# First-layer weights staged in fp32 and converted on the engines, and the first MLP group handed over inside SBUF, in a two-layer decoder trunk

### What is the reference?

```python
def mixer(h, ...):
    proj = jnp.einsum('bld,de->ble', h, w_in_l)     # 1024 -> 2816 columns
    # q, k, v: window attention (128) with sinks and partial rotary
    # q, f, i, g: HGRN2 gated recurrence, RMS norm, output gate
    ...

def trunk(x, ...):
    for l in range(DEPTH):                          # 2 layers
        h = rms_norm(x, attn_norm[l])
        mix, nk, nv, ns = mixer(h, ...)
        x = x + jnp.einsum('ble,ed->bld', mix, w_o[l])
        h = rms_norm(x, mlp_norm[l])
        u = jnp.square(jax.nn.relu(jnp.einsum('bld,df->blf', h, w_up[l])))   # 1024 -> 4096
        x = x + jnp.einsum('blf,fd->bld', u, w_down[l])                      # 4096 -> 1024
    return rms_norm(x, final_norm), ...
```

### What was edited?

Layer 0's w_in now comes in twelve fp32 halves through SyncE's queue into five staging buffers (three in xacc, two in the ring wd). ScalarE converts the even halves to bf16 in w_in_sb, VectorE the odd ones; half i + 5 is issued once half i is converted. GpSimd issues w_o once half 8 has landed, and the first MLP weights once half 10 has. For the three tiles of the first MLP group and the last of the second, VectorE writes the scaled input into hTm itself, and SyncE copies X into xacc; their store to hp, load of hTm and load of xacc fall away. The positions of UP in the list still follow a count of 9 steps after a tile is ready.

```diff
         groups.append(mixed[o:o + n])
         o += n
     assert o == len(mixed)
+    for gi, grp in enumerate(groups):
+        for slot, t in enumerate(grp):
+            t['direct'] = slot if gi == 0 or gi == 1 and slot >= len(groups[0]) else None
 
     ready = set()
     later_ready = []
...
             add('HT', t, half=half, fb=t['h'][half])
             yield
         for gi in range(4):
+            if not t['k']:
+                for i in {0: (0, 1, 2, 3), 1: (4, 5), 2: (6, 7), 3: (8, 9)}[gi]:
+                    add('WC', None, i=i)
             t['p%d' % gi] = win_proj[gi] = use('fb')
             add('P%d' % gi, t, fb=t['p%d' % gi])
             first('P%d' % gi, t['k'])
...
         add('QT', t, fb=t['qt'])
         yield
         for gi in (4, 5):
+            if not t['k'] and gi == 4:
+                add('WC', None, i=10)
+                add('WC', None, i=11)
             t['p%d' % gi] = win_proj[gi] = use('fb')
             add('P%d' % gi, t, fb=t['p%d' % gi])
             first('P%d' % gi, t['k'])
...
         for half in range(2):
             t['hm'].append(use('mb'))
             add('H2T', t, half=half, m=t['hm'][half], prior=h2_last[0])
-        add('H2', t)
-        h2_last[0] = t['k']
-        later_ready.append([LAG, t['g']])
+        if t['direct'] is None:
+            add('H2', t)
+            h2_last[0] = t['k']
+        later_ready.append([LAG if t['direct'] is None else LAG_D, t['g']])
 
     def B(t):
         t['bq'], t['bk'] = use('b0'), use('b1')
...
         if gi >= len(groups) or slot >= len(groups[gi]) or (gi, slot) in done_h or groups[gi][slot]['g'] not in ready:
             return
         done_h.add((gi, slot))
-        add('PLH', groups[gi][slot], gi=gi, slot=slot, u=up_end[slot])
+        if groups[gi][slot]['direct'] is None:
+            add('PLH', groups[gi][slot], gi=gi, slot=slot, u=up_end[slot])
 
     def load_x(gi, slot):
-        add('PLD', groups[gi][slot], gi=gi, slot=slot, prior=slot_prev[slot])
+        if groups[gi][slot]['direct'] is None:
+            add('PLD', groups[gi][slot], gi=gi, slot=slot, prior=slot_prev[slot])
         wait_pro.discard((gi, slot))
 
     def try_pro(gi, slot):
...
                 if t['smp']:
                     en.wait_ge(x_ms, t['k'])
 
+        def w_stage(i):
+            n = w_in_sb[i // 2].shape[2]
+            if i % 5 < 3:
+                st = xacc[:, i % 5 * 2:i % 5 * 2 + 2, :].rearrange("p a n -> p (a n)")
+            else:
+                st = wd_ring[i % 5 - 3][:].rearrange("p a n -> p (a n)").bitcast(F32)
+            return st[:, 0:4 * n].rearrange("p (k n) -> p k n", k=4), w_in_sb[i // 2][:, i % 2 * 4:i % 2 * 4 + 4, :]
+
+        def w_cast_done(en, i):
+            en.wait_ge(wc_dve if i % 2 else wc_act, i)
+
         def pe_program(en):
             e = en.e
 
             def project(t, gi, fb):
                 c0, c1 = WGRP[gi]
                 en.wait_ge(fb_done[fb % 2], fb - 2)
-                en.wait_ge((win_hw if t['l'] else win_ld)[gi], t['l'])
+                if t['l']:
+                    en.wait_ge(win_hw[gi], t['l'])
+                else:
+                    en.wait_ge(wc_act, 2 * gi)
+                    en.wait_ge(wc_dve, 2 * gi + 1)
                 for kc in range(8):
                     if kc % 4 == 0:
                         en.wait_ge(fb_done[t['h'][kc // 4] % 2], t['h'][kc // 4])
...
                     m, ntok, c, f0 = s['m'], s['ntok'], 2 * s['q'] + s['fc'] // 2, s['fc'] % 2 * 128
                     wu = wu_ring[c % 3]
                     en.wait_ge((wu_ld if s['q'] < PRE else wu_hw)[c % 3], c)
-                    for slot in s['ch']:
-                        en.wait_ge(hm_ld[slot], s['gi'])
+                    for slot, t_ in zip(s['ch'], s['on']):
+                        if t_['direct'] is None:
+                            en.wait_ge(hm_ld[slot], s['gi'])
+                        else:
+                            for n in t_['hm']:
+                                en.wait_ge(mb_done[n % 3], n)
                     en.wait_ge(mb_done[m % 3], m - 3)
                     for kc in range(8):
                         ins = e.matmul(MB[m % 3][:, 0:ntok], lhsT=wu[:, kc, f0:f0 + 128], rhs=hTm[:, kc, s['c0']:s['c0'] + ntok], start=(kc == 0), stop=(kc == 7))
...
                 kd_, t = s['kind'], s['t']
                 if kd_ == 'INIT':
                     en.wait_ge(pinit, 'z')
+                elif kd_ == 'WC':
+                    i = s['i']
+                    if i % 2 == 0:
+                        st, dst = w_stage(i)
+                        en.wait_ge(ws_ld[i % 5], i)
+                        e.activation(out=dst, in_=st, func=AF.Copy).then_inc(wc_act.h, wc_act.up(i))
                 elif kd_ == 'GM':
                     en.wait_ge(c_rest, 'all')
                     e.activation(out=esink[:], in_=esink[:], func=AF.Exp).then_inc(es_done.h, es_done.up('z'))
...
                     m, half = s['m'], s['half']
                     g0 = 24 + 8 * t['l'] + 4 * half
                     en.wait_ge(fb_done[0], 0)
-                    en.wait_ge(hp_st, s['prior'])
                     en.wait_ge(mb_full, m)
-                    ins = e.tensor_tensor(out=hst[:, half * 4:half * 4 + 4, :], in0=MB[m % 3][:].rearrange("p (k t) -> p k t", k=4),
+                    if t['direct'] is None:
+                        en.wait_ge(hp_st, s['prior'])
+                        dst = hst[:, half * 4:half * 4 + 4, :]
+                    else:
+                        dst = hTm[:, half * 4:half * 4 + 4, t['direct'] * 128:t['direct'] * 128 + 128]
+                    ins = e.tensor_tensor(out=dst, in0=MB[m % 3][:].rearrange("p (k t) -> p k t", k=4),
                                           in1=bc(gT[:, g0:g0 + 4], 2, [128, 4, 128]), op=ALU.mult)
                     ins.then_inc(mb_done[m % 3].h, mb_done[m % 3].up())
                 elif kd_ == 'SQ':
...
                 elif kd_ == 'DN':
                     m, np_, half, slot = s['m'], rows(t), s['half'], s['slot']
                     en.wait_ge(mb_full, m)
-                    en.wait_ge(xa_ld[slot], s['gi'])
+                    if t['direct'] is None:
+                        en.wait_ge(xa_ld[slot], s['gi'])
+                    else:
+                        en.wait_ge(xp_st[t['xs']], t['k'])
                     en.wait_ge(r2_rdy, t['k'])
                     xh = xacc[0:np_, slot, half * 512:(half + 1) * 512]
                     e.scalar_tensor_tensor(out=xh, in0=MB[m % 3][0:np_, :], scalar=r2t[0:np_, t['g']:t['g'] + 1], in1=xh, op0=ALU.mult, op1=ALU.add).then_inc(mb_done[m % 3].h, mb_done[m % 3].up())
...
                             own(e.memset(kT[i][g][:], 0.0))
                     own(e.memset(S[0][:], 0.0))
                     e.memset(S[1][:], 0.0).then_inc(pinit.h, pinit.up('z'))
-                    for gi in range(3):
-                        load_w_in(gi)
                 elif kd_ == 'W0':
                     n = s['n']
-                    if n < 3:
-                        en.wait_ge(win_ld[n], 0)
-                        load_w_in(n + 3)
-                    elif n == 3:
-                        en.wait_ge(win_ld[4], 0)
+                    if n == 0:
+                        en.wait_ge(ws_ld[8 % 5], 8)
                         load_w_o(0)
-                    elif n == 4:
-                        en.wait_ge(win_ld[5], 0)
+                    elif n == 1:
+                        en.wait_ge(ws_ld[10 % 5], 10)
                         load_wu(0, 0, 0)
                         load_wu(0, 0, 1)
+                    elif n < 5:
+                        pass
                     elif n == 5:
+                        w_cast_done(en, 3)
+                        w_cast_done(en, 8)
                         load_wd(0, 0, 0)
                     elif n == 6:
+                        w_cast_done(en, 4)
+                        w_cast_done(en, 9)
                         en.wait_ge(wo_ld[1], 0)
                         load_wu(0, 1, 2)
                         load_wd(0, 1, 1)
...
         def sp_program(en):
             e = en.e
 
+            def load_stage(i):
+                e.dma_start(out=w_stage(i)[0], in_=w_in[0][i // 2][:, i % 2 * 4:i % 2 * 4 + 4, :]).then_inc(ws_ld[i % 5].h, ws_ld[i % 5].up(i, 16))
+
             def load_cs(c0, n, key):
                 e.dma_start(out=cosp[:, 0:n, :], in_=c_cosp[:, c0:c0 + n, :]).then_inc(cs_ld.h, cs_ld.up(None, 16))
                 e.dma_start(out=sinp[:, 0:n, :], in_=c_sinp[:, c0:c0 + n, :]).then_inc(cs_ld.h, cs_ld.up(key, 16))
...
                     e.dma_start(out=X[0][:], in_=x_a[0:128, :]).then_inc(x_ld[0].h, x_ld[0].up(0, 16))
                     e.dma_start(out=gstage, in_=gains).then_inc(c_first.h, c_first.up(None, 16))
                     e.dma_start(out=identf[:], in_=c_identf).then_inc(c_first.h, c_first.up('all', 16))
+                    for i in range(5):
+                        load_stage(i)
```

(20 more changed lines are left out.)

### What did one profiled run look like?

The page is one execution under the profiler, slowest core; times in us unless marked ns, Lnnn a source line. Parts: engine busy times, 40 slices in busy tenths (PEclk is TensorE's granted clock), DMA queues, the critical chain, the costliest instruction groups (busy, mean ns, idle before and its releaser), DMA issues.

```text
span 2758.5 us, 53590 instructions; the slowest of 8 cores (2716.7 to 2758.5 us)
## 1 busy us (share of the span) xinstructions
PE 2486.1 (90%) x16249; PEld 1440.3 (52%) x16249; DVE 1527.8 (55%) x3176; ACT 1331.8 (48%) x3322; POOL 816.3 (30%) x1284
## 2 busy tenths in 40 slices
PE   3758999999699989989999999989899888999898
PEld 1335556666466555545555555545455445555454
DVE  0424555665366567646566555555456545567556
ACT  2545455565355533445555534454455655543312
POOL 2423223332233310233443312223344453320000
PEclk7889999999899999999999999999999999999999
DMA  9967546446777988796664973253233522245622
GB/s 171 140 94 178 169 144 175 131 134 158 170 144 157 197 218 263 177 210 157 155 160 130 230 229 108 93 174 141 81 104 114 195 85 85 60 121 165 201 95 96
DMA packets 202291, 414.14 MB, mean 150 GB/s; under 512 B 73136, under 2 KB 109152, under 8 KB 200544
## 3 DMA queue, kind: packets, MB, share of 16 engines
q1 hardware_dynamic: 170416, 334.44, 38.4%
q0 software_dynamic: 31600, 76.29, 18.9%
HBM read 405.04 MB, written 143.65 MB: 199 GB/s over the span
## 4 chain that ended last, share of the span: by engine, by line
PE 66%; DMA 10%; ACT 8%; issue 6%; DVE 5%; POOL 3%; SPq 1%; ACTq 0%; DVEq 0%; POOLq 0%
PE MB L1211 17%; PE MB L1219 17%; PE FB L991 14%; PE BB L1124 5%; DMA hTm<-hp 2%; PE FB L1012 1%; DMA wu<-w_ub 1%; DMA w_in_sb<-w_in 1%; PE MB L1021 1%; DMA x<-xacc 1%; PE BB L996 1%; PE FB L1036 1%; ACT uT L1464 1%; PE BB L1091 1%; POOL ft L1848 1%
## 5 line engine op out<-in xcount | busy, mean ns | idle before, releaser
L1211 PE MATMUL MB<-hTm,wu 128*128 128x384 bf16 (+3 forms) x4608 | 714.1, 300 | 69.6 <-DMA hTm<-hp 40.2
L1219 PE MATMUL MB<-wd,uT 128*128 128x512 bf16 x2880 | 731.6, 384 | 13.8 <-DVE xacc L1703 10.0
L1696 DVE TENSOR_TENSOR uT<-uT 128x384 bf16<-128x384 bf16 (+3 forms) x576 | 271.0, 471 | 621.1 <-ACT uT L1464 618.0
L1703 DVE SCALAR_TENSOR_TENSOR xacc<-MB,r2t,xacc 128x512 f32<-128x512 f32 x720 | 532.9, 746 | 144.7 <-PE MB L1219 133.9
L991 PE MATMUL FB<-w_in_sb,hT 128*128 128x512 bf16 (+1 forms) x2504 | 568.3, 372 | 38.7 <-DMA w_in_sb<-w_in 29.9
L1211 PEld LDWEIGHTS MB<-hTm,wu 128*128 128x128 bf16 x4608 | 436.0, 99 | 285.7 <-issue 91.2
L1464 ACT ACTIVATE uT<-MB 128x384 bf16<-128x384 f32 (+3 forms) x576 | 245.1, 427 | 534.2 <-PE MB L1211 531.6
L1219 PEld LDWEIGHTS MB<-wd,uT 128*128 128x128 bf16 x2880 | 270.5, 100 | 283.5 <-issue 41.5
L991 PEld LDWEIGHTS FB<-w_in_sb,hT 128*128 128x128 bf16 x2504 | 244.0, 99 | 286.8 <-issue 63.3
L1244 ACT ACTIVATE ft<-FB,sstat 128x512 f32<-128x512 f32 x135 | 92.7, 687 | 207.4 <-PE FB L991 202.9
L1124 PE MATMUL BB<-w_o_sb,tq 128*128 128x512 bf16 x720 | 173.2, 384 | 4.6 <-ACT tq L1389 4.3
(11 more groups left out here) (210 smaller groups left out, 3448.4 us busy)
## 6 DMA issues: line engine op xcount, KB each, us to landing
wu<-w_ub SPq DMA_DIRECT2D x136, 512.0 KB, 5.2
wd<-w_db SPq DMA_DIRECT2D x68, 1024.0 KB, 6.1
X<-x SPq DMA_DIRECT2D x53, 512.0 KB, 5.1
xp<-X SPq DMA_DIRECT2D x45, 512.0 KB, 4.5
xacc<-xp SPq DMA_DIRECT2D x43, 512.0 KB, 8.2
w_ub<-w_up POOLq DMA_DIRECT2D x40, 512.0 KB, 9.8
w_db<-w_dn POOLq DMA_DIRECT2D x20, 1024.0 KB, 18.2
x<-xacc SPq DMA_DIRECT2D x32, 512.0 KB, 5.9
```

Source lines behind the costliest of these rows:

```text
L1211: ins = e.matmul(MB[m % 3][:, 0:ntok], lhsT=wu[:, kc, f0:f0 + 128], rhs=hTm[:, kc, s['c0']:s['c0'] + ntok], start=(kc == 0), stop=(kc == 7))
L1219: ins = e.matmul(MB[m % 3][0:np_, :], lhsT=uT[s['ui']][:, fc, s['off']:s['off'] + np_], rhs=wd[:, fc, half * 512:(half + 1) * 512], start= ...
L1696: e.tensor_tensor(out=u_, in0=u_, in1=u_, op=ALU.mult).then_inc(usq_done.h, usq_done.up(un))
L1703: e.scalar_tensor_tensor(out=xh, in0=MB[m % 3][0:np_, :], scalar=r2t[0:np_, t['g']:t['g'] + 1], in1=xh, op0=ALU.mult, op1=ALU.add).then_in ...
```

### What were the times without the change?

| | |
|---|---|
| Time, median of 3 runs | 2751.71 us (2746.46 to 2878.84) |
| Profiled execution's own time | 2759.53 us |
| Its span (slowest of 8 cores, 2716.7 to 2758.5) | 2758.5 us |
| TensorE / VectorE / ScalarE / GpSimd busy | 90% / 55% / 48% / 30% |
| TensorE busy, 58 to 250 us | 130.4 of 192 us |
| TensorE busy, 300 to 600 us | 286.9 of 300 us |
| DMA engines busy, 17 to 100 us | 0.96 to 1.03 |
| First and last w_in product of the first tile start at | 17.22 and 55.13 us |

### What did the forecast say?

TensorE was taken as busy nearly all the time from about 250 us, so earlier gains should last: 9 + 23 = 32 us, 2751.7 - 32 = 2720 us, with 2698 to 2741 us in 8 of 10 cases.

### Did it help?

New time over old: 0.9936, so faster.

| | before | after |
|---|---|---|
| Median time | 2751.97 us (6 runs) | 2735.22 us (6 runs, 2730.88 to 2739.28) |
| Ratio to before | | 0.9936, 95% interval 0.9918 to 0.9954 |
| Profiled span, slowest core (all cores) | 2758.5 us (2716.7 to 2758.5) | 2732.3 us (2701.6 to 2732.3) |
| Steps below, median over the 8 cores of the profiled execution: | | |
| first w_in product starts | 18.4 us | 23.0 us |

All ratios here leave out executions in which the cores of a die, or of both, show a lower granted clock and take some per cent longer. By its ratio the kernel became 0.64% faster, 17.6 us of 2752 (by the interval 12.7 to 22.6), where 32 us were forecast; 2735 us lies inside the range that was given.

The account below looks back on a forecast made before the run.

Parts of the forecast that it names:

- The direct handover: First MLP group: TensorE's 28.4 us of waits for the scaled input, sent through hp, mostly go; counted as 23 us gained.
- The staged loading: Loading of layer 0's input weights at the start: last projection ends at about 49 us instead of 58.4, gaining 9 us.
- some more: Unsized addition to the 37 us for loading the input-weight halves, because w_o is let in behind half 8.
- an earlier end of the projections for an equal gain: Start of the kernel: what is won before about 250 us should last to the end, including the loading's 9 us.
- The sizes of the casts: New input-weight casts: about 2.1 us each, six on ScalarE, six on VectorE; only the last and some queueing add.
- The way to a slower end: Stage buffers serialise load and cast, projections end 15 us later, late weights eat the second gain: about 2765 us.

### Why was the prediction right in one half and wrong in the other?

**The direct handover, forecast at 23 us: right.** The step was that TensorE no longer waits for the first MLP group's input once VectorE writes it to its place in SBUF. Before, this input went through HBM and back while the DMA engines were full (busy to 0.96 from 145 to 176 us on the slowest core), and TensorE waited 19.5 to 28.4 us for it on the eight cores (median 23.6). With the handover alone the kernel took 0.9919 of the time before, 22.3 us less. The wait was gone, and the order of TensorE's instructions did not change. This is the main cause of the measured outcome: all of the gain of 17.6 us (ratio 0.9936) comes from it.

**The staged loading, forecast at 9 us: wrong.** The first layer's input weights came in twelve fp32 halves through the hardware queue, converted by ScalarE and VectorE, and no longer through GpSimd's converting queue. The step that failed is that the first tile's last projection would end at about 49 us instead of 58.4. It ended at 60.1 us after and 60.4 us before (medians of the cores), and the step behind it, the cumulative products, started 7.3 us later than before. With the staged loading alone the kernel took 1.0014 of the time before, 3.9 us more. The forecast divided 11.5 MB by the rate of the hardware queue, 37 us, and charged the load of the output weights with "some more"; from the first issue to the last landing the halves took 52.2 us (core 4). The DMA engines were busy to 0.93 in the first 60 us before, and to 0.95 after. Moving a load to another queue gave no free time there; it only decided who lands late:

- The output weights (4 MB in fp32), let in 3 halves before the end, shared the engines with the last halves; the last one took from 34.4 us at the latest to 54.7 us. With the small constants ahead of half 5, letting these weights in behind the last half moved the end of the last projection from 61.3 to 54.4 us. So the term "some more" was 6.9 us. The 5.4 us that are left to the forecast 49 were not taken apart.
- These 54.4 us are 6 us earlier than before the change. Order is the likely reason again: four loads of 512 KB, two of them later input tiles, which SyncE issued from 8.8 us on in the kernel before, beside the weights, stood behind all the halves here (issued from 34.2 us on, core 4). No run moved them by themselves.
- Three small constants (128, 128 and 12 KB) were issued behind all the halves and landed up to 32.6 us later; TensorE waited 5.8 to 10.5 us for them on the eight cores. Issued ahead of half 5 they cost no wait, and the cumulative products started at 62.6 us instead of 68.6.
- The constants that TensorE awaits before the first transposes were issued beside the first five halves and landed among them: 15.7 us after issue instead of 4.7 (same core). The first projection started at 23.0 us instead of 18.4. That the one causes the other is read from the trace alone; no run moved these loads.

The Trainium skill says the same on its page "DMA: Bandwidth & Descriptors", in "Issuing engines are not separate DMA queues": DMAs from ScalarE, SyncE or GpSimd "will ultimately run on the same 16 DMA engines and interleave with each other". The trace agrees: in the first 60 us (core 4) the two queues together took 93.0% of the engines' time before (72.5% by GpSimd's queue) and 94.5% after (67.1% by the hardware queue).

**A second place where time was given back.** The forecast also took an earlier end of the projections for an equal gain, and it was not. With the constants first and the output weights later, the first tile's projections ended 5.7 us earlier than after the change, but the ratio stayed at 0.9942: GpSimd stood 10.2 us in its own order until the output weights had landed, and TensorE waited 10.4 us for a product that GpSimd computes next. The same stop stood in the kernel before, where TensorE already waited 2.5 to 4.4 us for that product. With that one wait out as well, the ratio fell to 0.9887, 31.1 us less than before. That is 8.8 us beyond the handover alone, near the 9 us that were forecast. The intervals of the two (0.9869 to 0.9906 and 0.9901 to 0.9937) overlap, so the times alone do not settle these 8.8 us; the traces bear them out, as the first product of the MLP starts 9.0 us earlier (146.9 against 155.9 us). So by the medians nearly all of the 32 us was there to be had, with another order of loads and without GpSimd's stop. No run takes the stop out of the kernel with the handover alone, so what share of the 8.8 us is the loading's is not shown.

**The sizes of the casts were too high, and nothing hung on them.** The forecast put down 2.1 us each; a half of 2048 elements a partition took ScalarE 1.91 us and VectorE 1.23 us.

**The way to a slower end**, five staging buffers that serialise loads and casts so that the projections end 15 us later, did not come: they ended as before. Its mechanism came in small: SyncE's order held the small constants behind the halves.

The gap of 14.4 us between the 32 us forecast and the 17.6 us measured is thus in the main one term: the loading was put at 9 us less and measured 3.9 us more, 12.9 us in all; the rest is within the intervals. That 2735 us still lies in the range of 2698 to 2741 us is luck as far as the loading goes: the range was wide enough to hold a kernel in which one of the two gains does not come at all.

### What carries over to other kernels?

Where the DMA engines are full, as here to 0.93 and 0.95, a load that moves to another queue need not free anything: ask which tensors must land first, and put the small ones that the next step needs ahead of the large ones and the later ones behind. A round trip through HBM in such a stretch is long even for a small tile (here 14.8 us out and 15.3 us back for 256 KB), and handing the tile over inside SBUF takes it out whole. Before counting on an earlier end of a stage, follow every engine's own order behind it: a wait that stands there only to pace transfers can give all of it back.

### What was not expected of the hardware?

- VectorE converts fp32 to bf16 in SBUF faster than ScalarE: 128x2048 took 1.23 us (median) against 1.91 us. The Trainium skill's page "VectorE: DVE Perf Modes", "The perf-mode tier table", puts a copy of 2048 fp32 elements at 1227 ns; the trace agrees, here with bf16 written.
- A small load issued while large ones are under way can take as long as they do: the 12 KB of the sinks took 25.3 us from issue to landing before, beside weights on the other queue, and 32.6 us after, behind all the halves (same core, 4). With the load issued ahead of half 5, the output weights behind the last half and GpSimd's stop out, it took 5.5 us on that core.
